# First layer of an eight-core streaming encoder: new engine orders, weight scaling and state copy on VectorE, norm factor and a second input-gate bank in PSUM

## The edit

Every column keeps its operations; the steps in which they are done, and the order within a step, are new on all four engines. Distances in steps are now named: cast 1, gates 3, square 4, root 5, product 8, scan 9, state copy 10, HG 9, gate projection 6, output projection 17 behind the block's start. VectorE's taps belong to the step's own column (before, to the one before it). The state copy and the weight scaling move from GpSimd to VectorE. In blocks 0 to 4 GI alternates between two PSUM banks, its own and PW, which no output projection needs yet. The factor of the norm, GAIN, is copied into PSUM at the start (GP, over the two PG banks), and the norm of tiles 3 to 17 reads it there. The squares have eight slots (before six), so a root of four columns is one instruction; TI has 12 (13), LA 7 (8), SG 5 (6), XCb 6 (4). The fill of 16 unused columns of XNT with zeros goes. The prologue of layer B moves from step 93 to 94, its first iterations from 94, 96, 100 to 95, 97, 100.

The diff, cut to its core:

```diff
-NSTEP = 106
+NSTEP = 103
+K_CAST, K_GATE, K_SQ, K_ROOT, K_B, K_SCAN, K_HC, K_HG, K_PG, K_OUT = 1, 3, 4, 5, 8, 9, 10, 9, 6, 17
+NGP = 18
-NTI, NLA, NA2, NSG, NHG, NXC, NXP = 13, 8, 6, 6, 13, 4, 3
+NTI, NLA, NA2, NSG, NHG, NXC, NXP = 12, 7, 8, 5, 13, 6, 3
-S_PRO, S_IT = 93, {94: 0, 96: 1, 100: 2}
+S_PRO, S_IT = 94, {95: 0, 97: 1, 100: 2}
...
+    ePG = ExitStack()
+    ps("BELOW", [128, 4 * 512], st=ePG)
+    GP = ps("GP", [128, D], st=ePG)
+    ePG.close()
...
+    def gi_bank(j):
+        return PW if j < G0 and j % 2 else GI
...
     def half_tile(s):
-        k, u = divmod(s - 19, 8)
+        k, u = divmod(s - K_OUT, 8)
```

TensorE, with the gates' block now behind PG and PW:

```diff
-            j = s - 5
+            j = s - K_PG
...
+            j = s - K_GATE
...
-                e.wait_ge(s_ti, j)
+                e.wait_ge(s_ti, j - 1 if 1 <= j < G0 else j)
                 for kc in range(2):
-                    ins = e.matmul(GI[:, 0:n], WG[:, 1, 2 * p + kc, (cj % 2) * 128:(cj % 2) * 128 + 128],
+                    ins = e.matmul(gi_bank(j)[:, 0:n], WG[:, 1, 2 * p + kc, (cj % 2) * 128:(cj % 2) * 128 + 128],
...
```

ScalarE:

```diff
+        e.activation(GP[:, 0:512], GAIN[:, 0:512], AF.Copy)
+        e.activation(GP[:, 512:D], GAIN[:, 512:D], AF.Copy).then_inc(s_gp, 1)
...
+            if c >= 6 and k + 2 < NBLK:
+                ssq(3 * (k + 2) + c - 6)
+            if c == 0 and 1 <= k < NBLK - 1:
+                ssq(3 * (k + 1) + 2)
             if s < NG:
...
-                for lo, hi in (((0, 4),), ((4, 6), (0, 2)), ((2, 6),))[H % 3]:
-                    ins = e.activation(A2[:, lo:hi, 0:n], A2[:, lo:hi, 0:n], AF.Sqrt, bias=CONSTS[:, 2:3], scale=-1.0 / 16)
-                ins.then_inc(s_rt, 1)
+                lo = (j - 3) % NA2
+                e.activation(A2[:, lo:lo + 4, 0:n], A2[:, lo:lo + 4, 0:n], AF.Sqrt, bias=CONSTS[:, 2:3],
+                             scale=-1.0 / 16).then_inc(s_rt, 1)
...
```

VectorE:

```diff
+            gain = GP if 3 <= q < NGP else GAIN
-            g = s - 1
-            kg, cg = divmod(g, 8)
-            live = 0 <= g < NG
+            live = s < NG
...
+            j = s - K_HC
+            if 0 <= j < NG - NCH:
+                e.wait_ge(s_scan, j + 1)
+                e.tensor_copy(HC[:, j % NCH:j % NCH + 1], TI[:, j % NTI, W - 1:W]).then_inc(s_hc, 1)
             if live:
                 tap(2)
+            if s % 3 == 2 and 5 <= s < 5 + 3 * NJOB:
...
+                    e.tensor_scalar(WinB[:, kc, c0:c0 + D], BST[jb % 2][:, :], PVT[:, 112 + kc:113 + kc], None,
+                                    ALU.mult).then_inc(s_wb, 1)
...
```

GpSimd, what goes:

```diff
-                e.tensor_copy(HC[:, cj:cj + 1], TI[:, j % NTI, n - 1:n]).then_inc(s_hc, 1)
-                    e.tensor_tensor(WinB[:, kc, c0:c0 + D], BST[jb % 2][:, :],
-                                    PVT[:, 112 + kc:113 + kc].to_broadcast([128, D]), ALU.mult).then_inc(s_wb, 1)
-                e.memset(XNT[(k + 1) % 2][:, :, X0 + MAINC:X0 + SAMPC], 0.0).then_inc(s_xz, 1)
```

More of the change, by code:

```diff
@@ L531, in pe @@
                     e.wait_ge(s_wgb, 16)
+                    e.wait_ge(s_nrm, NGP)
                 if j - G0 >= 2:
@@ L551, in pe @@
                 ins.then_inc(s_wo, 1)
+            j = s - K_GATE
+            if 0 <= j < NG:
+                kj, cj = divmod(j, 8)
+                n = width(kj)
+                p = cj // 2
+                if j == 0:
+                    e.wait_ge(s_wg, 32)
+                e.wait_ge(s_xcb, 8 * kj + 2 * p + 2)
+                e.wait_ge(s_ea, j)
+                for kc in range(2):
+                    ins = e.matmul(GR[:, 0:n], WG[:, 0, 2 * p + kc, (cj % 2) * 128:(cj % 2) * 128 + 128],
+                                   XCb[:, (8 * kj + 2 * p + kc) % NXC, 0:n], start=(kc == 0), stop=(kc == 1))
+                ins.then_inc(s_r, 1)
+                e.wait_ge(s_ti, j - 1 if 1 <= j < G0 else j)
+                for kc in range(2):
+                    ins = e.matmul(gi_bank(j)[:, 0:n], WG[:, 1, 2 * p + kc, (cj % 2) * 128:(cj % 2) * 128 + 128],
+                                   XCb[:, (8 * kj + 2 * p + kc) % NXC, 0:n], start=(kc == 0), stop=(kc == 1))
+                ins.then_inc(s_i, 1)
             if s in S_IT:
@@ L931, in dve @@
                 tap(1)
-            if c == 1 and k + 1 < NBLK:
-                recip3(k + 1)
-            j = s - 10
+            j = s - K_SCAN
             if 0 <= j < NG:
@@ L969, in dve @@
                                 PW[0:n, :], ALU.add)._wait_ge(s_wo, 2 * m + f + 1).then_inc(s_x1, 1)
-            if s == 1:
+            if c == 1 and k + 1 < NBLK:
+                recip3(k + 1)
+            j = s - K_GATE
+            if 0 <= j < NG:
+                n = width(j // 8)
+                e.wait_ge(s_xcb, j + 1)
+                e.scalar_tensor_tensor(TI[:, j % NTI, 0:n], gi_bank(j)[:, 0:n], 1.0, TI[:, j % NTI, 0:n], ALU.add,
+                                       ALU.mult)._wait_ge(s_thi, j + 1).then_inc(s_ti, 1)
+            if 2 <= c < 5 and k + 1 < NBLK:
+                norm(3 * (k + 1) + c - 2)
+            j = s - K_PG
+            if G0 <= j < NG:
+                n = width(j // 8)
+                jj = j - G0
+                e.scalar_tensor_tensor(SG[:, jj % NSG, 0:n], SG[:, jj % NSG, 0:n], 1.0, PG[j % 2][:, 0:n], ALU.add,
+                                       ALU.mult)._wait_ge(s_tg, jj + 1).then_inc(s_sg, 1)
+            if live:
+                tap(3)
+            if s == 2:
                 e.wait_ge(s_const, 16 * NCONST)
@@ L1071, in pool @@
[L1071 to L1084 removed]
+            j = s - K_B
```

176 lines of the change are left out of this document (67 added, 109 removed).

## The computation

```python
def a_layer(x, conv_hist, h0, norm_g, w_in, conv_w, conv_b, wa, ba, wx, bx, lam, w_out):
    u = rms_norm(x, norm_g) @ w_in
    xb, gate = u[..., :D_RNN], u[..., D_RNN:]
    xc, conv_new = causal_conv(xb, conv_hist, conv_w, conv_b)      # four taps in time
    h, h_last = rglru(xc, h0, wa, ba, wx, bx, lam)
    y = (h * jax.nn.silu(gate)) @ w_out
    return x + y, conv_new, h_last
...
    r = jax.nn.sigmoid(gr)                # gr = xc @ wa + ba, in 4 blocks of 256
    i = jax.nn.sigmoid(gi)                # gi = xc @ wx + bx
    log_a = RG_C * r * jax.nn.log_sigmoid(lam.astype(jnp.float32))
    a = jnp.exp(log_a)
    b = jnp.sqrt(-jnp.expm1(2.0 * log_a)) * (i * xf)
    ...                                   # h[t] = a[t] h[t-1] + b[t]
```

## The kernel as it stood

| what | us |
|---|---|
| timed runs, 3 | 881.68, 886.54, 886.83; median 886.54 |
| profiled execution: its span, slowest core (core 2) | 881.3 |
| spans of the eight cores in it | 868.3 to 881.3 |
| busy in the span: PE, DVE, ACT, POOL | 631.0, 607.5, 548.1, 527.0 |

### One profiled run, no edit

The page is one execution under the profiler, slowest core; times in us unless marked ns, Lnnn a source line. Parts: engine busy times, 40 slices in busy tenths (PEclk is TensorE's granted clock), DMA queues, the critical chain, the costliest instruction groups (busy, mean ns, idle before and its releaser), DMA issues.

```text
span 881.3 us, 13591 instructions; the slowest of 8 cores (868.3 to 881.3 us)
## 1 busy us (share of the span) xinstructions
PE 631.0 (72%) x3727; PEld 333.4 (38%) x3777; DVE 607.5 (69%) x1086; ACT 548.1 (62%) x839; POOL 527.0 (60%) x518
## 2 busy tenths in 40 slices
PE   0156556564767679897998528759999999888754
PEld 0022223232333345454554213335555555455432
DVE  2565978778778978898988513246677577678843
ACT  3358777777868777777677343236665766675440
POOL 2436879788787988787878501134444455545451
PEclk9988877878789989999999958977888889999977
DMA  9946918543350525261413433594534554573231
GB/s 172 190 95 129 214 49 167 137 104 104 76 155 20 137 72 161 91 159 49 101 69 120 130 90 114 128 150 105 131 90 126 106 129 100 125 136 75 75 67 40
DMA packets 128800, 98.87 MB, mean 112 GB/s; under 512 B 102367, under 2 KB 110327, under 8 KB 128727
## 3 DMA queue, kind: packets, MB, share of 16 engines
q1 hardware_dynamic: 119367, 88.57, 40.3%
q0 software_dynamic: 9360, 9.44, 7.8%
HBM read 64.80 MB, written 18.19 MB: 94 GB/s over the span
## 4 chain that ended last, share of the span: by engine, by line
PE 28%; POOL 20%; issue 19%; ACT 15%; DMA 9%; DVE 5%; SPq 3%; POOLq 0%; ACTq 0%; DVEq 0%
PE P L432 6%; PE P L425 6%; POOL TI L1030 5%; POOL A L1037 4%; PE PW L549 4%; PE XP L505 3%; PE PG L535 3%; DMA X<-x1d 3%; POOL PTT L1020 3%; ACT PE L634 2%; POOL XCb L1048 2%; PE PS L405 2%; POOL WinB L1083 2%; ACT A L716 2%; DMA QNT<-QN 2%
## 5 line engine op out<-in xcount | busy, mean ns | idle before, releaser
L1020 POOL TENSOR_TENSOR PTT<-PE,EAB 128x1024 bf16<-128x1024 f32 x68 | 145.4, 2140 | 150.7 <-ACT PE L634 150.5
L505 PE MATMUL XP<-XNT,WinX 128*128 128x387 bf16 (+1 forms) x704 | 152.6, 369 | 25.8 <-DMA XNT<-XNK 24.7
L915 DVE SCALAR_TENSOR_TENSOR TI<-XP,PVT,TI 128x384 f32<-128x384 f32 (+1 forms) x264 | 154.3, 593 | 9.6 <-ACT TI L683 8.4
L425 PE MATMUL P<-WinB,X1T 128*128 128x512 bf16 x525 | 139.1, 414 | 3.8 <-DVE X L835 2.2
L634 ACT ACTIVATE PE<-PS,MNEG 128x1024 f32<-128x1024 f32 x68 | 75.4, 1109 | 96.7 <-PE PS L405 95.8
L518 PE MATMUL GR<-XCb,WG 128*128 128x384 bf16 (+1 forms) x176 | 49.7, 369 | 115.7 <-POOL XCb L1048 89.8
L1048 POOL CAST XCb<-TI 128x384 bf16<-128x384 f32 (+1 forms) x88 | 74.3, 845 | 89.3 <-DVE TI L915 89.3
L944 DVE TENSOR_TENSOR_SCAN TI<-LA,HC,TI 128x384 f32<-128x384 f32 (+1 forms) x88 | 117.1, 1330 | 3.2 <-POOL TI L1030 3.0
L1030 POOL TENSOR_TENSOR TI<-A,TI 128x384 f32<-128x384 f32 (+1 forms) x88 | 105.7, 1202 | 16.2 <-ACT A L716 16.2
L505 PEld LDWEIGHTS XP<-XNT,WinX 128*128 128x128 bf16 x704 | 77.3, 110 | 92.7 <-issue 57.0
L683 ACT ACTIVATE TI<-XP,PVT 128x384 f32<-128x384 f32 (+1 forms) x88 | 58.2, 662 | 62.0 <-PE XP L505 49.9
(11 more groups left out here) (120 smaller groups left out, 1114.5 us busy)
## 6 DMA issues: line engine op xcount, KB each, us to landing
XS<-xt SPq DMA_DIRECT2D x32, 512.0 KB, 4.0
x1d<-XR SPq DMA_DIRECT2D x18, 512.0 KB, 3.1
X<-x1d SPq DMA_DIRECT2D x18, 512.0 KB, 4.2
XR<-xt SPq DMA_DIRECT2D x17, 512.0 KB, 3.5
BST<-w_in_b SPq DMA_DIRECT2D x16, 512.0 KB, 4.7
yp<-X SPq DMA_DIRECT2D x16, 512.0 KB, 2.7
WinX<-w_in_a POOLq DMA_DIRECT2D x4, 512.0 KB, 27.3
WinG<-w_in_a POOLq DMA_DIRECT2D x1, 2048.0 KB, 20.4
```

What stands on the lines that cost most here:

```text
L425: ins = e.matmul(P[:, half * 512:(half + 1) * 512], v3(X1T[f % 3])[:, kc, :], WinB[:, kc, c0 + half * 512:c0 + (half + 1) * 512], start=(k ...
L505: ins = e.matmul(XP[s % NXP][:, 0:n + 3], WinX[:, kc, c * 128:(c + 1) * 128], XNT[k % 2][:, kc, X0 - 3:X0 + n], start=(kc == 0), stop=(kc ...
L915: e.scalar_tensor_tensor(TI[:, g % NTI, 0:n], XP[g % NXP][:, t:t + n], PVT[:, 8 * t + cg:8 * t + cg + 1], TI[:, g % NTI, 0:n], ALU.mult, A ...
L1020: e.tensor_tensor(PTT[st % 2][:, :].rearrange("p (b j q) -> p b j q", b=2, j=4), PX[st % 2][:, :].rearrange("p (b j q) -> p b j q", b=2, j=4),
```

## Measured

The edit saved 3.9% of the run time.

| what | us |
|---|---|
| timed runs before, median of 4 | 884.92 (881.68 to 886.83) |
| timed runs after, median of 4 | 849.41 (847.26 to 851.22) |
| ratio | 0.9614, 95% interval 0.9573 to 0.9655 |
| profiled execution after: its span, slowest core (core 6) | 850.2 |
| spans of the eight cores in it | 834.7 to 850.2 |

The account below looks back on a forecast made before the run. Blocks 1 to 4 were held bound by a loop of waits through VectorE and tanh, blocks 7 to 9 by three nearly full engines. Stage terms of -45.6 on 881.3 gave 836, plus 5.2 for timed runs: 841 us, range 820 to 874.

Parts of the forecast that it names:

- The loop: Taps, cast, gate matmuls, tanh, back to VectorE: taps one step sooner end the gate-product wait, 24.2 us in blocks 1 to 4.
- The other chains have room too: Roots come as early as before; the second gate bank ends GI's wait for the gate product in blocks 0 to 4.
- The sign named for a loop that stays: A gate product on VectorE that waits as long as before would show the third rival.
- VectorE, per operation: Scan falls to 1.01 us; added are 80 copies at 0.156 us and 18 weight scalings, 0.85 us per 1024 columns.
- the race of 70 ns: A scan starting 70 ns ahead of a GpSimd operation goes first and takes 1.01 us.
- the first rival: The square starts sooner, the scan stands behind it in blocks 1 to 5: 32 us back, 871 us; chance 0.14.
- GpSimd: GpSimd loses 18 scalings at 2.01 us and 80 state copies.
- The other terms: Block 0 -4 us, blocks 5 and 6 -9.5, blocks 7 to 9 -10.2, block 10 +1.2, passage -2.
- Block 10's new wait: The first tap waits for TI, which waits for VectorE's history copies: about 0.8 us x 8 = 6.4 us.
- The passage: Passage into the second layer: prologue one step later, fewer output projections behind it, -2 us (between -8 and +4).
- The second rival: Waits come back behind ScalarE's bursts or TensorE, first half at 4.5 us a step: 876 to 880 us; chance 0.10.
- the third: Gate-product wait stays and VectorE carries the added work on top: 42 us slower, 929 us; chance 0.08.

Follow-up runs that it names:

- the two runs of it: WoutA's load moved from step 20 to 23 in the changed kernel, 830.2 us; moved from step 20 to 19 in the kernel before, 892.7 us.
- the run that brought the loop back: Changed kernel with the gates two steps behind their column in place of three: 890.9 us, ratio 1.0111.

## Afterwards

### Why the prediction was nearly right, and which step of it failed

*The loop.* Right, and larger than its own share of the sum: without the step won between taps and gates the change loses 1% instead of gaining 4%. The step of 4.16 us forecast for blocks 1 to 4 came at 4.02 in blocks 3 and 4. That "The other chains have room too" was right for the new orders; for the step alone it is not, as the kernel before with sooner taps shows in blocks 7 to 9. By the waits there, the gain of TensorE's stage needed the new places of PG and the gates as well. The sign named for a loop that stays, a wait at the gate product, would have misled: in the run that brought the loop back the wait stood at the first tap.

*VectorE, per operation.* The scan was forecast at 1.01 us and took 1.03; the race of 70 ns on which it rests was read rightly, and the first rival (0.14) is a real mechanism whose condition was not met. Of 28 scans of the profile after that start 75 to 95 ns ahead of a square, 27 take 1.00 us. The Trainium skill says that this is an exclusive lock and not a split of bandwidth (Trainium Architecture — The Big Picture, What this means for kernel authors); the rows agree, as one of the two keeps its 1.00 or 0.83 us and the other pays. The copy was set at 0.156 us and took 0.122, the scaling at 0.85 and took a median of 0.740 (0.734 to 0.861 up to block 5, 1.20 for the last three). The estimate of 0.69 us, which the prediction worked out from the Trainium skill (VectorE: DVE Perf Modes, The perf-mode tier table), was the closer one. The norm's factor in PSUM was counted as nothing and is worth 0.2 us for each of 15 norms, about 3 us of VectorE time, which the timed runs hardly show.

*GpSimd.* Here the prediction failed. It counted what GpSimd loses, 18 scalings and 80 copies, and for blocks 1 to 4 the sum took nothing else from it. It did not follow that GpSimd's program also issues the load of WoutA, that a GpSimd and a loop that run faster reach step 20 sooner in relation to SP's transposes, and that the load was 0.47 us behind the last of these. 11 to 13 us are this stall, by the two runs of it, one way (11.4) and the other (12.6); blocks 1 to 4 took 14.4 beyond the forecast. Without it the forecast of 841 would have been too high: the ratio with the load moved, 0.9431, makes it some 835.

*The other terms.* Block 0 gained 6.5 us where 4 were taken; the sooner taps alone, in the kernel before, bring as much there (26.0 us). Blocks 5 and 6 took 73.3 us as forecast, but out of other parts: VectorE is busy for 66.5 us there (67.9 in the sum) and waits 4.1 for ScalarE's TI and 2.3 for GpSimd's product, where the sum had 3.5 for GpSimd's chain and 1.9 of small waits; that it comes out to the tenth is luck. Blocks 7 to 9 gained 3 us more, as TensorE's clock was granted in full there (1.00, the level of 2.4 GHz throughout, against 0.96) and its busy time fell from 115.42 to 110.91. Block 1 is 5 us over the step of blocks 3 and 4; moving WinG's load took up to 1.8 of it, and the rest was not tried. Block 10's new wait was set at 6.4 us and is 8.9:

```profile
L929 DVE SCALAR_TENSOR_TENSOR TI<-XP,PVT,TI 128x288 f32<-128x288 f32 x24 | 12.3, 512 | 8.9 <-ACT TI L699 8.9
```

The passage came within 0.2 us. The second rival (waits behind ScalarE's bursts) shows only as 6.0 us ahead of the first tap in block 1 and 6.4 in blocks 3 and 4, of which 2.95 still belong to the stall; the third, that the wait at the gate product stays, did not come.

### What to carry to other kernels

When an engine is relieved, list the DMAs that its program issues, and place each in real time against the other queues' transfers before and after: an issue in the same step of the code is not the same moment. Look for large loads that stand less than a few us behind a small transfer on which a stage hangs, and tie them to that transfer, or move them by some steps. Compare packets and not only bytes: here a transpose with as many packets as the load, and an eighth of its bytes, lasted as long as the load. A step of slack in a software pipeline shows its worth only if every chain through the same engines has it too, so try the shortest edit alone before the gain is put down to it.

### What the runs showed of the hardware

A 2 MB load issued by GpSimd 1.18 us or more ahead of a 128 x 1024 transpose issued by SP held that transpose until the load was over: where the load was ahead of the third transpose, XP of block 3 started 20.6 to 23.2 us after the load's issue on the slowest core (28.1 where the load was ahead of all three transposes), and the load itself lands 18.1 us after its issue in the changed kernel. Issued 0.24 us or more behind the last transpose it cost nothing, nor 0.12 us ahead of it on core 1 of the run with the gates two steps behind (block 2: 42.0 us). The Trainium skill says that transfers issued by different engines run on the same DMA engines and interleave (DMA: Bandwidth & Descriptors, Issuing engines are not separate DMA queues). The trace agrees: 636 packets of the load and 632 of SP's queue in 9 us, though with 1.30 and 0.20 MB. Where the load was 4 us or more ahead, SP itself was held in a transpose, for 7.64 to 13.05 us, in place of 1.24. Why was not tried.

Between VectorE and GpSimd a start that is only just ahead is not enough. On the slowest cores of all these profiles, a scan that started 0 to 14 ns ahead of a GpSimd TENSOR_TENSOR stood behind it in all 17 cases; with 16 to 47 ns it kept about 1.00 us in 29 of 35, with 48 to 150 ns in 189 of 195. A one-column copy of 0.14 us put off what stood behind it by only 60 ns. One scan of the profile after, at 81.56 us, took 2.67 us with 79 ns of lead. It is the scan of the second column, 3.8 us behind the issue of WinG's load by GpSimd, and takes 2.65 to 2.67 us on all eight cores; in the kernel that loads WinG seven steps later it takes 1.49 to 1.50 on all eight. So it comes with that load; how is not shown.
